# Reordering queue programs in the mixer stage of a hybrid decoder block

**Trace summary.** How to read it: one execution, slowest core, us unless ns; L and a number is a source line. 1 busy time by engine, 2 the same in 40 slices (tenths; PEclk the granted TensorE clock), 3 DMA queues, 4 the chain that set the end, 5 groups by cost and what they waited for, 6 DMA issues and landing times.

```text
span 1324.8 us, 15480 instructions
## 1 busy us (share of the span) xinstructions
PE 1218.6 (92%) x5850; PEld 635.2 (48%) x5850; DVE 481.8 (36%) x831; ACT 265.9 (20%) x485; POOL 69.8 (5%) x77
## 2 busy tenths in 40 slices
PE   7999999999989999898998899898989899898985
PEld 6899888888753333333333333333333333333332
DVE  6986455464532222232222223222222233222225
ACT  5756445434230000000000000000000000000002
POOL 3320000000000000000000000000000000000000
PEclk9999999999899999999999999998999999998997
DMA  8424623654668999999999999999999999999992
GB/s 277 146 80 90 133 97 127 239 206 191 254 283 353 430 428 428 429 427 429 430 428 428 427 429 428 428 429 429 428 427 428 428 428 430 429 428 428 428 429 97
DMA packets 62969, 454.26 MB, mean 343 GB/s; under 512 B 5563, under 2 KB 26332, under 8 KB 37724
## 3 DMA queue, kind: packets, MB, share of 16 engines
q1 hardware_dynamic: 61788, 452.88, 83.6%
q10 hardware_dynamic: 1152, 0.98, 0.2%
HBM read 451.35 MB, written 2.49 MB: 343 GB/s over the span
## 4 chain that ended last, share of the span: by engine, by line
PE 54%; DMA 39%; ACT 2%; DVE 2%; issue 1%; SPq 1%; DVEq 0%; ACTq 0%
DMA ring_mem<-in_w_up 38%; PE psum L1595 21%; PE psum L1285 6%; PE psum L1618 5%; PE psum L1483 2%; PE psum L1485 2%; PE psum L1484 2%; PE psum L1440 2%; PE psum L1596 1%; PE psum L1558 1%; PE psum L1280 1%; DMA ring_mem<-in_w_in 1%; PE psum L1630 1%; SPq L388 1%; ACT ring_mem L610 1%
## 5 line engine op out<-in xcount | busy, mean ns | idle before, releaser
L1595 PE MATMUL psum<-ring_mem,arena 128*64 128x512 f32 x1008 | 462.0, 613 | 57.2 <-DMA ring_mem<-in_w_up 57.0
L1596 PE MATMUL psum<-ring_mem,arena 128*64 128x512 f32 x1008 | 463.1, 614 | 0.0
L1595 PEld LDWEIGHTS psum<-ring_mem,arena 128*64 128x64 f32 x1008 | 138.8, 141 | 353.6 <-issue 353.5
L1618 PE MATMUL psum<-ring_mem,arena 128*64 128x512 f32 x1024 | 243.6, 631 | 0.5 <-issue 0.5
L1204 DVE SCALAR_TENSOR_TENSOR arena<-psum,arena 64x512 f32<-64x512 f32 x32 | 24.2, 756 | 479.8 <-ACT arena L744 479.7
L1211 DVE TENSOR_TENSOR arena<-psum,arena 128x512 f32<-128x512 f32 x256 | 156.0, 682 | 1.9 <-PE psum L1631 0.9
L1618 PEld LDWEIGHTS psum<-ring_mem,arena 128*64 128x64 f32 x1024 | 74.7, 146 | 154.6 <-issue 154.6
L1596 PEld LDWEIGHTS psum<-ring_mem,arena 128*64 128x64 f32 x1008 | 139.0, 141 | 0.0
L744 ACT ACTIVATE arena<-psum,arena 64x512 f32<-64x512 f32 x32 | 21.9, 684 | 479.9 <-PE psum L1596 479.8
L1219 DVE TENSOR_TENSOR y_lo<-psum,y_hi 128x512 fp32r<-128x512 f32 x64 | 41.2, 686 | 191.5 <-ACT y_hi L751 191.5
L1285 PE MATMUL psum<-arena,ring_mem 128*128 128x256 f32 x448 | 101.0, 385 | 0.0
(11 more groups left out here) (323 smaller groups left out, 1014.2 us busy)
## 6 DMA issues: line engine op xcount, KB each, us to landing
ring_mem<-in_w_down SPq DMA_DIRECT2D x64, 2048.0 KB, 18.2
ring_mem<-in_w_gate SPq DMA_DIRECT2D x63, 2048.0 KB, 16.1
ring_mem<-in_w_up SPq DMA_DIRECT2D x63, 2048.0 KB, 20.5
ring_mem<-in_w_in SPq DMA_DIRECT2D x8, 2048.0 KB, 9.3
ring_mem<-in_w_out SPq DMA_DIRECT2D x8, 2048.0 KB, 8.5
arena<-in_x SPq DMA_DIRECT2D x4, 1024.0 KB, 6.0
ring_mem<-in_w_glu SPq DMA_DIRECT2D x2, 2048.0 KB, 7.8
ring_mem<-in_w_in SPq DMA_DIRECT2D x2, 1024.0 KB, 12.8
```

What stands on the lines that cost most here:

```text
L1595: g = mm(psum[0:64, 0, :], rows[:, 8 * half + c, :], wg[:, c, :], start=st, stop=sp_)
L1596: u = mm(psum[64:128, 0, :], rows[:, 8 * half + c, :], wu[:, c, :], start=st, stop=sp_)
L1618: last = mm(psum[64 * (n % 2):64 * (n % 2) + 64, 2 + n // 2, :], hid[:, 2 * half + c, :], w[:, c, 512 * n:512 * n + 512], start=(half == 0 ...
```

**Starting point.**

| what | value |
|---|---|
| median of 3 runs (lowest, highest) | 1326.67 us (1321.16, 1328.12) |
| profiled execution: its own time, its span | 1326.67 us, 1324.8 us |
| TensorE (PE) busy | 1218.6 us, 92% of the span |
| VectorE (DVE), ScalarE (ACT) busy | 481.8 us, 265.9 us |
| mean granted TensorE clock | 0.961 |
| PE's waits from 25 to 420 us of the span, all that the view of waits lists | 3.4, 1.8, 0.9, 0.6 (two), 0.5, 0.4, 0.4 us |
| PE's 1.8 us wait | line 1377, the first attention transpose, for ScalarE's copies of line 610 |
| first product of `w_out` starts at | 239.57 us |

**Reference program.**

```python
h = rmsnorm(x, g_norm_mix)
q, k, v, u = split(h @ w_in)            # 1024, 128, 128, 1024 columns
attn = sliding_window_attention(q, k, v, sinks, rel_bias)   # 16 heads of 64, window 128
y = s5_scan(u)                          # 64 groups of 16 channels, 64 complex states
y = gelu(y + d_skip * u)
ssm = y * sigmoid(y @ w_glu + b_glu)
x = x + concat(rmsnorm(attn), rmsnorm(ssm)) @ w_out
x = x + hierarchical_moe(rmsnorm(x))    # 32 experts, top 2 inside the best group
out = rmsnorm(x, g_final)
```

**Change tried.** No instruction is added or removed; calls change places in three engines' programs. On TensorE the broadcast of the reciprocal norms (`ones` by `rstd_diag`) goes ahead of all of projection piece 1 instead of between its halves; the first half's `ssm_output(0)` goes ahead of `keys`, and `keys` then waits for all four u pieces; in the attention loop the scores of the pair two steps ahead go in front of the transposes. On VectorE `scan(0)` goes ahead of `u_piece(2)`; `skip(1)` goes ahead of `q_piece(6)`; the last two q pieces are read in steps 2 and 4 instead of 3 and 5; and the gating of the GLU columns moves from steps 6 to 9 to the end of steps 5 to 8. ScalarE's sigmoids move in the same way, and its reads of the attention output stand ahead of them.

```diff
--- before.py
+++ after.py
@@ -673,13 +673,12 @@
                 sc.wait_ge(gated_y_ready, c + 1)
                 nc_s.activation(mix_hi[:, 8 + c, :], gated_y[c % 2], ACT.Copy, scale=g_ssm[:, c:c + 1]).then_inc(y_hi_out, 1)
 
-            def glu_gates(j, rows):
+            def glu_gates(j):
                 sc.wait_ge(glu_mm, 2 * j + 2)
                 for c in (2 * j, 2 * j + 1):
                     if c >= 2:
                         sc.wait_ge(gated_y_ready, c - 1)
                     nc_s.activation(sgate[c % 2], psum[:, 0, T * (c % 2):T * (c % 2) + T], ACT.Sigmoid, bias=b_glu[:, c:c + 1]).then_inc(glu_sig, 1)
-                attn_rows(rows)
                 for c in (2 * j, 2 * j + 1):
                     y_parts(c)
 
@@ -689,10 +688,8 @@
                     exps(b)
                 if b == 0:
                     ssm_outputs(1)
-                if 2 <= b < 6:
+                if b >= 2:
                     attn_rows(b - 2)
-                if b >= 6:
-                    glu_gates(b - 6, b - 2)
                 if 1 <= b < 9:
                     probs_back(b - 1)
                 if b == 1:
@@ -700,6 +697,8 @@
                     gelu(1)
                 if b == 8:
                     split_weights(0)
+                if 5 <= b < 9:
+                    glu_gates(b - 5)
             split_weights(1)
             sc.wait_ge(mean2_ready, 1)
             nc_s.activation(stat[:, 8:12], stat[:, 8:12], ACT.Sqrt).then_inc(root2_ready, 1)
@@ -946,8 +945,8 @@
             input_half(1, 0)
             input_half(1, 1)
             output_half(1)
+            scan(0)
             u_piece(2)
-            scan(0)
             u_piece(3)
             turn_tables(1)
             scan(1)
@@ -1042,16 +1041,17 @@
                     maxima(b)
                 if 1 <= b < 9:
                     normalise(b - 1)
-                if b in (1, 3, 5):
-                    q_piece(6 + b // 2)
                 if b == 1:
                     skip(1)
-                if b >= 6:
-                    glu_gated(b - 6)
+                    q_piece(6)
+                if b in (2, 4):
+                    q_piece(6 + b // 2)
                 if b >= 2:
                     attn_rest(b - 2)
                 if b == 8:
                     weights_rest(0)
+                if 5 <= b < 9:
+                    glu_gated(b - 5)
             v.wait_ge(glu_mm, 8)
             weights_rest(1)
             v.wait_ge(ysum_mm, 1)
@@ -1393,14 +1393,12 @@
                 last.then_inc(pv_mm, 1)
 
             project_first()
-            w = take().rearrange("p (c n) -> p c n", c=DC)
-            column_products(1, w, 0)
             pe.wait_ge(xT_act, DC // 2)
             pe.wait_ge(diag_x, TB)
             for b in range(TB):
                 last = mm(psum[:, 7, P * b:P * b + P], ones[:, :], rstd_diag[:, b, :], start=True, stop=True)
             last.then_inc(rstd_mm, 1)
-            column_products(1, w, 1)
+            project(1)
             pe.wait_ge(table_ready, 1)
             mm(psum[0:NH, 6, 0:384], table[0:33, :], onehot[0:33, :], start=True, stop=True).then_inc(row_done, 1)
             ssm_transposes(0, 0)
@@ -1417,12 +1415,11 @@
             ssm_transposes(1, 0)
             column_products(3, w, 1)
             ssm_transposes(1, 1)
-            pe.wait_ge(u_out, 3)
+            ssm_output(0)
+            pe.wait_ge(u_out, 4)
             w = take().rearrange("p (c n) -> p c n", c=DC)
             keys(w)
-            ssm_output(0)
             ssm_inject(1)
-            pe.wait_ge(u_out, 4)
             values(w)
             ssm_toeplitz(1)
             pe.wait_ge(v_out, 2)
@@ -1445,9 +1442,9 @@
                     pe.nop().then_inc(consumed, 1)
 
             for b in range(8):
-                attn_transposes(b)
                 if b + 2 < 8:
                     attn_scores(b + 2)
+                attn_transposes(b)
                 if b < 4:
                     n, m = 7 + b // 2, b % 2
                     if m == 0:
```

**Forecast.** TensorE was taken to bound the kernel until the experts start; waits of 3.5 + 1.4 + 2.8 + 7.2 + 14.9, less 1 for old waits, about 29 us, plus about 3 for clock falls, gave 1358 us, range 1344 to 1369.

**Effect.** Change in run time: +3.4%.

| what | before | after |
|---|---|---|
| median of the timed runs (lowest, highest) | 1325.8 us (1321.16, 1328.12) | 1368.99 us (1362.33, 1374.43) |
| ratio of the runs, 95% interval | | 1.0339 (1.0288 to 1.0392) |
| profiled execution: its own time, its span | 1326.67, 1324.8 us | 1374.26, 1372.6 us |
| TensorE busy, with 5850 instructions in both | 1218.6 us | 1234.4 us |
| mean granted TensorE clock | 0.961 | 0.949 |

The change made the kernel 3.4% slower. Its 21 executions lie in two groups, 8 at 1361 to 1364.5 us and 13 at 1373.7 to 1376 us, with none between. The four timed ones are two of each, so their median lies in the gap, where no execution does; the profiled one belongs to the upper group.

What follows compares the result with a forecast made beforehand.

Steps and rivals of the forecast that it cites:

- TensorE bounds the stage, and every stall moves the expert stream: Until the experts start, TensorE waits under 5 us between 25 and 345 us, so each new stall delays everything behind it.
- The norm broadcast, 3.5 us of waiting for VectorE's operand: Right after the first projection, ending at 27.46 us, TensorE waits 3.5 us for the operand VectorE writes until 30.92.
- The output product ahead of keys, 1.4 us of waiting: `ssm_output(0)`, now in front of `keys`, still waits about 1.4 us for the scan.
- Query pieces, skip and scores in steps 0, 1 and 3 of the attention loop, 2.8 + 7.2 us: Step 0 waits 2.8 us more for q piece 6; v products and transposes in steps 1 and 3 wait 7.2 us together.
- The GLU gating, 14.9 us of waiting: Steps 5 to 7: VectorE gates before maxima and normalising, so the next transposes wait 5.4, 6.2 and 3.3 us.
- A few such falls add about 3 us: Clock falls after waits, like the old one to 0.81 (next product 8.7 instead of 7.1 us), add about 3 us.
- The way to the other side: VectorE reaches each step early enough to hide the added waits; only the old 1.8 us goes: 1325 us, faster 0.03.

**Why the direction was right and the size was not.**

**The main cause.** Two costs of similar size make up the slowdown. The new order makes TensorE, which bounds the kernel until the experts start, stand idle for VectorE 27.5 us longer; and the idle gaps lower TensorE's clock, so that the same products take 22.7 us longer in the profiled execution. With the gaps filled by dummy products, which save no waiting, the changed kernel took 1352.1 us, and the granted clock up to `w_out` was 1.00 instead of 0.90: it was then 27.6 us over the kernel before, which is the size of the waits. The forecast was 1358 us; the measured median is 1369.0 us against 1325.8. That median, of four executions, falls by chance between two groups of executions, at 1361 to 1364.5 us (8 of 21) and 1373.7 to 1376 us (13 of 21), of which the profiled one is in the upper; the forecast is too low for either.

**TensorE bounds the stage, and every stall moves the expert stream: right.** The first `w_out` product started 49.9 us later in the changed kernel, and the span grew by 47.8 us. The stage behind it took 1083.2 us against 1085.2.

**The norm broadcast, 3.5 us of waiting for VectorE's operand: right.** The wait was 3.7 us. Not forecast: the projection behind it ran slower and, with the broadcast itself, took 1.6 us more.

**The output product ahead of keys, 1.4 us of waiting: right in the wait, wrong in what it costs.** The wait was 1.4 us. In the upper group of executions it cost 10 us more: the clock fell from full to half speed (1.2 of 2.4 GHz) 2.6 us after the wait and stayed low for the rest of the product, 18.2 us instead of 10.7, and for the first part of keys, 9.3 us instead of 6.9. With this one wait filled by dummy products, all four runs lay at 1361.9 to 1365.4 us, and none at 1374. With only the broadcast, the scan and the output product changed there were two groups again, at 1331 and 1339 us, and a profile of the lower one shows the same 1.4 us wait with the clock at 1.00 behind it. So this single place makes the two groups.

**Query pieces, skip and scores in steps 0, 1 and 3 of the attention loop, 2.8 + 7.2 us: right within a microsecond or so.** The wait for piece 6 was 4.5 us in place of the old 1.8 (2.7 more); the v products in steps 1 and 3 waited 1.3 us each, as forecast 1.2, and the transposes behind them 1.9 us each, forecast 2.4. Putting these parts of the loop back, on top of the gating, took 12 us off the lower group of runs and 15 us off the upper: the 9.0 us of waits, and slower products behind them. They were not put back one by one.

**The GLU gating, 14.9 us of waiting: right.** The transposes of pairs 5, 6 and 7 waited 5.1, 5.6 and 3.1 us, 13.8 in all, because VectorE idled under the GLU product and did the maxima and the normalising, which those transposes need, only after it. With the gating alone put back the kernel took 1349.1 us, 20 us less in each group of runs. That is more than the waits: the slower products behind them made up the rest.

**"A few such falls add about 3 us": the step that failed.** The forecast saw one fall in the old trace, a 1.8 us wait followed by a product of 8.7 instead of 7.1 us, which cost 1.6 us; its 3 us are two of these. In the profiled execution products ran slower in eight places: 1.6 us at the broadcast, 10.0 at the output product and keys, 1.1 in step 0 (where the old kernel had its own fall), 1.6 each in steps 2 and 4, and 2.2, 2.5 and 1.8 in steps 5 to 7 with their transposes. That is 22.4 of the 22.7 us to be explained. Two errors lie in it. The new waits were not counted out: in this profile every one of 1.4 us and more has slower products behind it. And the size was taken from one query product, which was back at full clock part of the way through (0.81 over its 8.7 us), while the output product was at 0.50 until its end. The output product's fall is missing in the lower group; with its wait filled, the profile still has 12.6 us of lower clock, four times the 3 us: from the first projection to `w_out` it took 266.2 us, 40.0 more than the kernel before, and 27.4 of these are waits and dummy products.

**The way to the other side** (VectorE reaches each step early enough for the new order to hide the waits) did not happen at any of these places. In step 5 VectorE waited 7.9 us for the sigmoids, although the scores that it takes next had been ready since 229.3 us, 12 us before it began to gate.

**Two levels of the clock.** Cut into single microseconds, the query product behind the 4.5 us wait has a granted clock of 0.50 up to 187 us, 0.67 in the next and 1.00 from 188 us on, so that a mean like 0.81 stands for a part at half speed and a part at full speed. The Trainium skill, "TensorE: Matmul & The Clock Gate", Part 1 (What's actually happening), has the array's clock gated between two levels, 1.2 and 2.4 GHz, by how busy it has lately been; the traces agree on the levels, 0.50 and 1.00. The Trainium skill says in the same part that the phase of this monitor is not tied to the kernel, so that the same kernel can have a different number of slow products in each run. The runs here fit that, though none shows the phase: the clock fell at the 1.4 us wait in some executions and not in others, 11 us apart.

**What stays open.** Why the fall at the output product comes in some executions only: 13 of 21 of the changed kernel's lie in the upper group. Why the clock stayed at half for 20 us there, and for 3 to 6 us behind the other waits: the output product is made of small products of 64 columns, but no run tried another size. With the attention loop put back, the upper group stood at 1339.3 us where the sum gave 1342; its profile is of the lower group, so the 3 us can't be placed.

**What to carry to other kernels.**

When a change makes a busy TensorE wait, price the wait twice: the idle time, and the slower clock of what follows, which you look for in the old trace as the granted clock behind each gap that is already there, and count once for each new gap. Take it as a rough size only: here one gap cost 1.6 us and another 10, and one of 1.9 us cost nothing in one execution. A call moved ahead of independent work on an in-order engine stops that work too: ask what that engine used to do during the wait it now takes. When runs of one kernel lie in two groups, look for a gap so short that the clock may or may not fall.

**What was not expected of the hardware.**

Adding 118 matrix instructions of no use made the changed kernel faster: 1352.1 us, against 1361 to 1364.5 us in one group of its executions and 1373.7 to 1376 us in the other. A gap of 1.4 us was followed by half the clock for about 20 us in the profiled execution (95.6 to 116.0 us); with the same gap and the attention loop put back, another kept 1.00. The 1.8 us gap that lowered the clock to a mean of 0.81 over the next product in the kernel before was 1.9 us long in that same execution and did not lower it: the product behind it took 7.1 us, not 8.7.
